# Two row buffers and seven raw slots, with six more wide tiles and a split expert sum, in a fused transformer layer

## The chip, the cores and the metric

The kernel runs on one core of one Trainium2 chip. The metric is the device time of one execution in microseconds; for the kernel before it is the median of three runs.

## The reference

One layer: a hybrid mixer (compressed, selected and window attention beside a gated linear recurrence), cross attention with a memory, and a layer of product-key experts, each with a residual and a layer norm. All is float32. The change lies in the expert layer:

```python
x2  = layer_norm(alpha * x1 + cross_attention(x1, mem))     # 256 tokens of 1024
q   = x2 @ wq                                                # 8 heads, two keys of 64 per head
s1, s2 = top 16 of each half's 128 sub-key scores            # per token and head
e   = the 16 best of the 16 x 16 sums: numbers of 16384 experts, gate = softmax(scores)
a   = gelu(down[e] . x2)                                     # down, up: 16384 rows of 1024
ff  = sum over the 128 chosen experts of gate * a * up[e]
out = layer_norm(alpha * x2 + ff)
```

## The kernel before, in words

**Everything before the experts** (some 300 us) is a stream of 75 weight tiles of 128 x 1024 (`N1` = 75). The expert layer then streams the whole tables: 128 tiles of `down` and 128 of `up`, each 128 x 1024 floats (512 KB), whatever experts are chosen. Float32 is done with the faster type fp32r: every operand is split in a high and a low part, and a product is high x high + high x low + low x high.

**Three stages move a weight tile.** SyncE loads tile n into a raw slot (line 720) as soon as TensorE has used the tile that held the slot; there are `RING` = 6 slots (two more early on and for the last tiles, `slot` at 295). ScalarE copies it into one of four high buffers (`split`, line 840), VectorE (GpSimd for the first 34) subtracts to get the low part in place (`rest`, line 1101). TensorE waits for the low part (`lo_wait`).

**The order is written out by hand.** `TABLE_ORDER` (360 to 409) is one list of named steps, down tile 0 to 127 and up tile 0 to 127, with all side work between them; every engine walks it in the same order and does its share of each step, so a wait of one step holds up all later steps on that engine. ScalarE and VectorE do, at down step j, the splits of tiles j+4 and j+3.

**Down.** Tile j gives H[:, j, :], the 128 experts' dot products for 256 - 32 = 224 tokens (`SD`), into one of six banks in turn (`down_bank`). The plain form has per 128 rows three matmuls of 224 columns (`three`, 1645 to 1647). The wide form, for the tiles in `WIDE` (36 to 121), has one of 448 columns, high x (high, low) side by side, and one of 224 (1990, 1992). Its two halves are then added: ScalarE copies the right half to H (1035), VectorE adds the left half two steps later (`add_low`, 1536, `SUM_LAG`), ScalarE applies the gelu three steps later (1038, `GELU_LAG`). A plain tile takes one gelu from the bank (1040). A bank is free for its next tile, or for up's chunks, when VectorE has added it (wide) or ScalarE has read it (plain): `bank_free`, 1971. Up tile 0 waits for the last down tile of each of its first six banks (line 2067).

**Gates.** For groups of 8 tokens VectorE builds one-hot tables (1518 to 1521) that TensorE multiplies (`gates`, 2011 and 2012) to spread the chosen gates over all experts; VectorE multiplies them into H (1531). In the down stage they come every second tile or so from tile 64 on. GpSimd saves and reloads part of the tables.

**Up.** Tile j's H is split into `act_two` (ScalarE 1083, VectorE 1623), four tiles ahead, and multiplied with the up tile in eight chunks of 128 output columns (`up_chunk`, 2050 and 2051), held in PSUM over all tiles. The last 8 tiles are done token-wise in `last` (2036), where the chunk sums are turned back (2040).

**The last 32 tokens are apart** (`APART`): the rows of their chosen experts are gathered, and they take no part in the wide matmuls. Each of 128 partitions stands for a token and a head; there are two sets of 16 tokens and 16 experts each. GpSimd gathers a 128 x 1024 tile of rows by index (an indirect DMA, line 806), five steps ahead of its use, into one of `ROWS` = 3 buffers in turn; it first waits until the row that lay in the buffer has been used (line 805). A `product` multiplies a down row with the token (VectorE 1543); a step later `dot` sums it on ScalarE (1045). `coef` makes gelu times gate. A `raise` adds an up row times its coefficient to `raised_x` (1566, 1569). `DOT_AT` and `RAISE_AT` say in which steps; `x_apart` are copies of the tokens' rows (copy_x, 776), `apart_w` the gates (820). At the end `last` adds `raised_x` with plain float32 matmuls against a 0/1 matrix `of_token` (2025), before the second half of the tokens; the norm and the output follow.

## Time and profile before

| | us |
|---|---|
| three runs | 1004.39, 1004.5, 1005.44; median 1004.5 |
| the profiled execution | 1006.37 |
| its span in the profile | 1004.6 |
| TensorE busy in the span | 989.7 |
| VectorE, ScalarE, GpSimd busy | 821.8, 557.2, 242.9 |

The profile is of one execution. Busy times of TensorE count overlapping matmuls once and their ends are modelled, so a busy TensorE may still be waiting for its weights. The prediction is made against the profiled execution's rows and then put on the median.

### The profile page before, as it was taken

The numbers are of one execution on the slowest core, as the hardware profiler recorded it, in microseconds if no ns is written. First come the engines' busy times: TensorE is split into PE (matmuls) and PEld (weight loads), VectorE is DVE, ScalarE is ACT, GpSimd is POOL, SyncE is SP. The second block draws the span as 40 slices with busy tenths as digits, with TensorE's granted clock in tenths as the row PEclk, the third lists the DMA queues.
The fourth block names the chain that finished last, engine by engine and source line by source line (L and its number), as shares of the span: only waits on it lengthen the run. The fifth ranks groups of instructions, "written<-read, shape, count | busy, mean of one in ns | idle before, by whom it ended". The sixth has DMA issues, their size and how long they took to land.

```text
span 1004.6 us, 18875 instructions
## 1 busy us (share of the span) xinstructions
PE 989.7 (99%) x7420; PEld 917.1 (91%) x7420; DVE 821.8 (82%) x1470; ACT 557.2 (55%) x970; POOL 242.9 (24%) x239
## 2 busy tenths in 40 slices
PE   9999999999999999998999999999999999999997
PEld 8988898898889999998999999999999999999984
DVE  5577766855959999986999999788989978788774
ACT  5555545455464546686666666544444457655560
POOL 3000000100057996236211120122212133222100
PEclk9999999999999999999999999999999999999999
DMA  9953334563355667899788888788888888989851
GB/s 316 379 177 103 106 105 147 180 224 103 127 163 171 192 197 222 275 316 302 254 282 278 278 270 272 238 278 289 276 289 274 297 282 290 313 306 316 299 187 42
DMA packets 67510, 236.46 MB, mean 235 GB/s; under 512 B 9312, under 2 KB 9872, under 8 KB 67040
## 3 DMA queue, kind: packets, MB, share of 16 engines
q1 hardware_dynamic: 49536, 178.28, 53.5%
q0 software_dynamic: 17312, 56.47, 16.8%
q8 instruction: 59, 0.97, 0.4%
q10 hardware_dynamic: 576, 0.52, 0.2%
q14 instruction: 27, 0.22, 0.1%
HBM read 224.72 MB, written 8.39 MB: 232 GB/s over the span
## 4 chain that ended last, share of the span: by engine, by line
PE 87%; DVE 8%; DMA 3%; ACT 1%; issue 1%; SPq 0%; DVEq 0%; ACTq 0%
PE psG L1645 9%; PE psG L1647 8%; PE psG L1646 8%; PE psG L2050 5%; PE psS L2050 5%; PE psT L2050 5%; PE psT L1990 4%; DVE lo L1101 3%; PE psG L1990 3%; PE psS L1990 3%; PE psO L2050 3%; PE psG L2051 2%; PE psS L2051 2%; PE psT L2051 2%; PE psT L1992 2%; PE psO L1645 2%
## 5 line engine op out<-in xcount | busy, mean ns | idle before, releaser
L840 ACT ACTIVATE hi<-raw 128x1024 fp32r<-128x1024 f32 x325 | 342.3, 1056 | 189.1 <-PE psO L1647 78.9
L1101 DVE TENSOR_TENSOR lo<-raw,hi 128x1024 fp32r<-128x1024 f32 x291 | 354.0, 1220 | 54.0 <-ACT hi L840 53.7
L769 POOL TENSOR_TENSOR lo<-raw,hi 128x1024 fp32r<-128x1024 f32 x34 | 84.3, 2486 | 97.4 <-ACT hi L840 96.8
L1645 PE MATMUL psG<-b_two,hi 128*128 128x224 f32 (+1 forms) x352 | 98.8, 281 | 0.4 <-ACT hg_t L873 0.4
L1647 PE MATMUL psG<-b_two,lo 128*128 128x224 f32 (+1 forms) x352 | 97.3, 276 | 0.0
L1646 PE MATMUL psG<-b_two,hi 128*128 128x224 f32 (+1 forms) x352 | 97.3, 276 | 0.0
L1623 DVE TENSOR_TENSOR act_two<-H,act_two 128x224 fp32r<-128x224 f32 x128 | 49.3, 388 | 50.0 <-ACT act_two L1083 49.4
L2050 PE MATMUL psG<-act_two,hi 128*128 128x448 f32 x240 | 84.8, 384 | 0.0
L2050 PE MATMUL psS<-act_two,hi 128*128 128x448 f32 x240 | 82.6, 375 | 0.0
L2050 PE MATMUL psT<-act_two,hi 128*128 128x448 f32 x240 | 82.5, 375 | 0.0
L1990 PE MATMUL psT<-b_two,hi 128*128 128x448 f32 x240 | 77.2, 378 | 0.0
L806 POOL DMA_INDIRECT rows<-in_up,expert x32 | 42.5, 1327 | 136.7 <-PE psO L1647 62.9
L1990 PE MATMUL psS<-b_two,hi 128*128 128x448 f32 x224 | 72.3, 379 | 0.6 <-DVE lo L1101 0.6
L1990 PE MATMUL psG<-b_two,hi 128*128 128x448 f32 x224 | 72.2, 378 | 0.0
L1645 PEld LDWEIGHTS psG<-b_two,hi 128*128 128x128 f32 x352 | 67.6, 192 | 2.1 <-issue 2.0
L1646 PEld LDWEIGHTS psG<-b_two,hi 128*128 128x128 f32 x352 | 67.6, 192 | 0.1
L1647 PEld LDWEIGHTS psG<-b_two,lo 128*128 128x128 f32 x352 | 67.6, 192 | 0.0
L2051 PE MATMUL psG<-act_two,lo 128*128 128x224 f32 x240 | 63.7, 265 | 0.0
L2051 PE MATMUL psS<-act_two,lo 128*128 128x224 f32 x240 | 63.6, 265 | 0.0
L2051 PE MATMUL psT<-act_two,lo 128*128 128x224 f32 x240 | 63.6, 265 | 0.0
L1992 PE MATMUL psT<-b_two,lo 128*128 128x224 f32 x240 | 63.4, 264 | 0.0
L806 POOL DMA_INDIRECT rows<-in_down_rows,expert x32 | 44.0, 1374 | 71.0 <-ACT rows L1045 33.4
(407 smaller groups left out, 2774.4 us busy)
## 6 DMA issues: line engine op xcount, KB each, us to landing
raw<-in_down SPq DMA_DIRECT2D x128, 512.0 KB, 4.5
raw<-in_up SPq DMA_DIRECT2D x128, 512.0 KB, 5.0
raw<-in_w_stream SPq DMA_DIRECT2D x73, 512.0 KB, 4.1
one_kept<-one POOLq DMA_DIRECT2D x28, 256.0 KB, 4.9
one<-one_kept POOLq DMA_DIRECT2D x28, 256.0 KB, 5.1
w<-in_w SPq DMA_DIRECT2D x4, 512.0 KB, 12.6
x_apart<-x POOLq DMA_DIRECT2D x24, 64.0 KB, 5.7
xT<-in_xT SPq DMA_DIRECT2D x4, 256.0 KB, 5.4
```

The lines of the kernel that those rows point to most:

```text
L769: pool.tensor_tensor(lo[slot(n)][:], raw[slot(n)][:], hi[hi_slot(n)][:].bitcast(FP32), ALU.subtract)\
L806: pool.indirect_dma_start(rows[j % ROWS][:], None, a["down_rows" if use == "product" else "up"], bass.IndirectOffsetOnAxis(expert[:, q // ...
L840: act.activation(hi[hi_slot(n)][:], raw[slot(n)][:], ACT.Copy).then_inc(hi_done, 1)
L1101: dve.tensor_tensor(lo[slot(n)][:], raw[slot(n)][:], hi[hi_slot(n)][:].bitcast(FP32), ALU.subtract)\
L1623: dve.tensor_tensor(act_two[act_slot(j)][:, 1, :], H[:, j, :], act_two[act_slot(j)][:, 0, :].bitcast(FP32), ALU.subtract)\
L1645: pe.matmul(out, hi_l, hi_r, start=start, stop=False)
L1646: pe.matmul(out, hi_l, lo_r, start=False, stop=False)
L1647: return pe.matmul(out, lo_l, hi_r, start=False, stop=stop)
L1990: pe.matmul(out.rearrange("p (b n) -> p b n", b=2)[:, :, 0:SD], wh[:, k, :], b_two[:, :, k, 0:SD], start=k == 0, stop=False)
L1992: mm = pe.matmul(out[:, S:S + SD], wl[:, k, :], b_hi[:, k, 0:SD], start=False, stop=k == KD - 1)
L2050: pe.matmul(out[:, 0:2 * SD], hi[s][:, cut], two[:].rearrange("p a n -> p (a n)"), start=st, stop=False)
L2051: mm = pe.matmul(out[:, 0:SD], lo[slot(n)][:, cut], two[:, 0, :], start=False, stop=end)
```

## The change

One more raw slot and one row buffer less. `WIDE` runs to the last down tile, and the additions and gelus that lag behind it are done in up step 0. The steps of the products from the twelfth on are moved (all of the first set by step 80, all of the first 24 by step 112). The second copy of the token rows is made at the start, the gate weights are fetched in eight pieces from step 50. The sum `raised_x` is split into high and low (up steps 82 and 114), and `last` adds it with fp32r matmuls against all 128 tokens' columns. Some buffers lie elsewhere. Left out of the diff: one assertion, and four new semaphores.

```diff
@@ -80,3 +80,3 @@
 LAST = 8
-RING = 6
+RING = 7
 GATE_SCALE = 2.0 ** 15
@@ -251,4 +251,4 @@
 DECODE = 8
-WIDE = list(range(36, 122))
-DOT_AT = ([44 + 2 * q for q in range(11)] + [67 + 4 * q for q in range(13)]
+WIDE = list(range(36, E_TILES))
+DOT_AT = ([44 + 2 * q for q in range(11)] + [66, 70, 74, 77, 80] + [84 + 4 * q for q in range(8)]
           + [E_TILES + 61 + 2 * q for q in range(8)])
@@ -256,4 +256,5 @@
 COEF_AT = [DOT_AT[SPAN * i + SPAN - 1] + 3 for i in range(SETS)]
+SPLIT_AT = [E_TILES + 82, E_TILES + 114]
 X_USE = [0] * SPAN + [1] * 8 + [2] * 8
-X_AT, WEIGHTS_AT = (E_TILES + 57, 58), 62
+X_AT, WEIGHTS_AT = E_TILES + 57, 50
 USE = sorted([(at, "product", q) for q, at in enumerate(DOT_AT)] + [(at, "raise", q) for q, at in enumerate(RAISE_AT)])
@@ -261,3 +262,3 @@
 GATHER_AHEAD = 5
-ROWS = 3
+ROWS = 2
 WIDE_CHUNKS, SWITCH = 6, 60
@@ -277,6 +278,6 @@
     out = []
-    for j in range(E_TILES):
+    for j in range(E_TILES + GELU_LAG):
         if j - GELU_LAG in WIDE:
             out.append(j - GELU_LAG)
-        if j not in WIDE:
+        if j < E_TILES and j not in WIDE:
             out.append(j)
@@ -350,6 +351,8 @@
     out += [("dot", q) for when, what, q in USE if what == "product" and when == at - 1]
-    if at in X_AT:
-        out.append(("copy_x", 2 - X_AT.index(at)))
-    if at == WEIGHTS_AT:
-        out.append(("weights", 0))
+    if at == X_AT:
+        out.append(("copy_x", 2))
+    if 0 <= at - WEIGHTS_AT < PH:
+        out.append(("weights", at - WEIGHTS_AT))
+    if at in SPLIT_AT:
+        out.append(("split_raised", SPLIT_AT.index(at)))
     if at in COEF_AT:
@@ -471,5 +474,5 @@
         late_at = place["at"]
-        route_s = sb("route_s", [P, PH * NT, 2 * NK], at=R_at + 108 * 1024)
-        place["at"] = R_at + 76 * 1024
-        x_apart = [sb(f"x_apart{i}", [P, D], at=R_at + (152, 213, 80)[i] * 512) for i in range(3)]
+        route_s = sb("route_s", [P, PH * NT, 2 * NK], at=R_at + 104 * 1024)
+        place["at"] = R_at + 72 * 1024
+        x_apart = [sb(f"x_apart{i}", [P, D], at=R_at + (144, 213, 80)[i] * 512) for i in range(3)]
         X_H = -(-46 * 1024 // (SD * 4))
@@ -511,3 +514,2 @@
         apart_w = sb("apart_w", [P, SETS, TOPK])
-        of_token = sb("of_token", [P, 3 * SPAN])
         raised_x = [sb(f"raised_x{i}", [P, D], at=at) for i, at in enumerate((B_at + 8192 + 4 * SD * 4, R_at + 36 * 1024))]
@@ -515,2 +517,8 @@
         part_x = sb("part_x", [P, KD - WIDE_CHUNKS, SD], at=R_at + 44 * 1024)
+        raised_hi = [sb(f"raised_hi{i}", [P, D], F32R, at=R_at + (56 + 4 * i) * 1024) for i in range(SETS)]
+        raised_lo = [sb(f"raised_lo{i}", [P, D], F32R, at=at)
+                     for i, at in enumerate((B_at + 8192 + 4 * SD * 4, R_at + 36 * 1024))]
+        of_token = sb("of_token", [P, P + SPAN], at=R_at + 64 * 1024)
+        of_token_r = sb("of_token_r", [P, P + SPAN], F32R, at=R_at + 65 * 1024)
+        RAISED_H = -(-66 * 1024 // (SD * 4))
         TURNED_H = -(-(48 * 1024 + KD * SD * 4) // (SD * 4))
@@ -792,2 +802,3 @@
             copy_x(0)
+            copy_x(1)
             pool.wait_ge(expert_ready, 1)
@@ -809,4 +820,3 @@
                 elif what == "copy_x":
-                    if j == 2:
-                        pool.wait_ge(act_lo, X_H)
+                    pool.wait_ge(act_lo, X_H)
                     copy_x(j)
@@ -818,5 +828,4 @@
                         own = slice(P - APART + i * SPAN, P - APART + (i + 1) * SPAN)
-                        for h in range(PH):
-                            pool.dma_start(apart_w[h * SPAN:(h + 1) * SPAN, i, :], chosen_s[own, PH + h, :])\
-                                .then_inc(apart_w_in, 16)
+                        pool.dma_start(apart_w[j * SPAN:(j + 1) * SPAN, i, :], chosen_s[own, PH + j, :])\
+                            .then_inc(apart_w_in, 16)
                 elif what == "gates" and j + 1 < GROUPS:
@@ -1027,2 +1036,7 @@
 
+            def gelu_sum(j):
+                if j in WIDE:
+                    act.wait_ge(h_sum, WIDE.index(j) + 1)
+                    act.activation(H[:, j, :], H[:, j, :], ACT.Gelu).then_inc(h_out, 1)
+
             act.wait_ge(const_in, 16 * 5)
@@ -1035,5 +1049,3 @@
                         act.activation(H[:, j, :], src[:, S:S + SD], ACT.Copy).then_inc(h_low, 1)
-                    if j - GELU_LAG in WIDE:
-                        act.wait_ge(h_sum, WIDE.index(j - GELU_LAG) + 1)
-                        act.activation(H[:, j - GELU_LAG, :], H[:, j - GELU_LAG, :], ACT.Gelu).then_inc(h_out, 1)
+                    gelu_sum(j - GELU_LAG)
                     if j not in WIDE:
@@ -1062,2 +1074,10 @@
                     act.activation(turned_x[:, j, :], chunk_bank(j)[:, SD:2 * SD], ACT.Copy).then_inc(fold_low, 1)
+                elif what == "split_raised":
+                    if j == 0:
+                        act.wait_ge(act_lo, RAISED_H)
+                    act.wait_ge(raised, SPAN * (j + 1))
+                    act.activation(raised_hi[j][:], raised_x[j][:], ACT.Copy).then_inc(raised_high, 1)
+                    if j == SETS - 1:
+                        act.wait_ge(of_token_ready, 1)
+                        act.activation(of_token_r[:], of_token[:], ACT.Copy).then_inc(of_token_out, 1)
                 elif what == "turn_query":
@@ -1084,2 +1104,5 @@
                 elif what == "up" and j + DEPTH < E_TILES - LAST:
+                    if j == 0:
+                        for late in range(GELU_LAG):
+                            gelu_sum(E_TILES - GELU_LAG + late)
                     split(UP + j + DEPTH)
@@ -1548,6 +1571,2 @@
                     dve.wait_ge(apart_w_in, 16 * PH * SETS)
-                    step(dve.memset(of_token[:], 0.0))
-                    step.wait()
-                    step(dve.tensor_reduce(of_token[:, SPAN:2 * SPAN], ident[:].rearrange("p (h t) -> p t h", t=SPAN),
-                                           AX.X, ALU.add))
                 dve.wait_ge(apart_gelu, i + 1)
@@ -1572,2 +1591,13 @@
 
+            def split_raised(i):
+                if i == 0:
+                    dve.wait_ge(act_hi, RAISED_H)
+                    step(dve.memset(of_token[:], 0.0))
+                    step.wait()
+                    dve.tensor_reduce(of_token[:, P - SPAN:P], ident[:].rearrange("p (h t) -> p t h", t=SPAN),
+                                      AX.X, ALU.add).then_inc(of_token_ready, 1)
+                dve.wait_ge(raised_high, i + 1)
+                dve.tensor_tensor(raised_lo[i][:], raised_x[i][:], raised_hi[i][:].bitcast(FP32), ALU.subtract)\
+                    .then_inc(raised_low, 1)
+
             def fold(c):
@@ -1592,2 +1622,4 @@
                     raise_rows(j)
+                elif what == "split_raised":
+                    split_raised(j)
                 elif what == "fold":
@@ -1595,2 +1627,5 @@
                 elif what == "up":
+                    if j == 0:
+                        for late in range(SUM_LAG):
+                            add_low(E_TILES - SUM_LAG + late)
                     if j + 3 < E_TILES - LAST:
@@ -2021,8 +2056,10 @@
                     if t == 1:
-                        pe.wait_ge(raised, APART)
+                        pe.wait_ge(raised_low, SETS)
+                        pe.wait_ge(of_token_out, 1)
                         for i in range(SETS):
+                            own = of_token_r[:, (SETS - 1 - i) * SPAN:(SETS - 1 - i) * SPAN + P]
                             for c in range(2):
-                                pe.matmul(psT[P - APART:P, c * 512:(c + 1) * 512],
-                                          of_token[:, (SETS - 1 - i) * SPAN:(SETS - 1 - i) * SPAN + APART],
-                                          raised_x[i][:, c * 512:(c + 1) * 512], start=i == 0, stop=i == SETS - 1)
+                                half = slice(c * 512, (c + 1) * 512)
+                                pe.matmul(psT[:, half], own, raised_hi[i][:, half], start=i == 0, stop=False)
+                                pe.matmul(psT[:, half], own, raised_lo[i][:, half], start=False, stop=i == SETS - 1)
                     for columns in ((0, 1),) if t == 0 else ((0,), (1,)):
```

## Rows read from the trace of the kernel before

**Rows 1.** The page: the span, and the chain that ended last by engine.
```profile
span 1004.6 us, 18875 instructions
...
PE 87%; DVE 8%; DMA 3%; ACT 1%; issue 1%; SPq 0%; DVEq 0%; ACTq 0%
```

**Rows 2.** Stretches: us, then busy us of each engine, clock, DMA share, GB/s.
```profile
460.00:480.00 20.00, 17.12 (x134) 15.78 (x133) 16.34 (x22) 15.40 (x32) 12.97 (x20) 1.00 0.84 276
480.00:560.00 80.00, 78.92 (x673) 73.44 (x672) 79.49 (x123) 53.43 (x101) 14.79 (x22) 1.00 0.84 276
860.00:940.00 80.00, 80.00 (x512) 76.36 (x511) 66.26 (x83) 43.76 (x68) 22.04 (x17) 1.00 0.90 310
```

**Rows 3.** The chain that ended last, in order of time: start, us, what.
```profile
459.42 10.73 DMA raw<-in_down
...
470.17 1.07 ACT hi L840
```

**Rows 4.** Timeline of TensorE at 475: start, us, instruction, idle before, releaser.
```profile
475.64 0.20 PE L2011 MATMUL psO<-one,one 128*128 128x64 f16 x1 [2.26 <-DVE one L1521]
```

**Rows 5.** The chain's end: last token tiles, matmuls of 512 columns.
```profile
967.71 11.16 PE psS L2036 x48
...
980.65 3.55 PE psT L2025 x8
```

**Rows 6.** Timeline of TensorE: down tile 122, up tile 0, its fifth chunk.
```profile
631.02 0.35 PE L1645 MATMUL psG<-b_two,hi 128*128 128x224 f32 x1
...
647.18 0.37 PE L2050 MATMUL psG<-act_two,hi 128*128 128x448 f32 x1
...
648.43 0.37 PE L2050 MATMUL psT<-act_two,hi 128*128 128x448 f32 x1
```

**Rows 7.** Timeline of ScalarE: the last gelu of a wide tile.
```profile
639.33 0.39 ACT L1038 ACTIVATE H<-H 128x224 f32<-128x224 f32 x1 [1.09 <-PE psS L1647]
```

**Rows 8.** Timeline of VectorE: act 2 and act 3 at the seam.
```profile
648.99 0.69 DVE L1623 TENSOR_TENSOR act_two<-H,act_two 128x224 fp32r<-128x224 f32 x2 [1.73 <-ACT act_two L1083]
```

**Rows 9.** Timeline of GpSimd's queue, 390 to 480 us.
```profile
394.49 7.62 POOL L797 DMA_DIRECT2D expert<-expert_tok  x16 [8.37 <-DVE expert_tok L1604]
...
423.45 0.98 POOL L806 DMA_INDIRECT rows<-in_down_rows,expert  x1 [0.30 <-issue]
428.33 1.29 POOL L806 DMA_INDIRECT rows<-in_down_rows,expert  x1 [3.90 <-ACT rows L1045]
...
454.62 3.93 POOL L776 DMA_DIRECT2D x_apart<-x  x8
...
470.15 7.72 POOL L820 DMA_DIRECT2D apart_w<-chosen_s  x16
```

**Rows 10.** Timeline of VectorE: the second and the eleventh product.
```profile
425.03 1.22 DVE L1543 TENSOR_TENSOR rows<-rows,x_apart 128x1024 f32<-128x1024 f32 x1
...
472.71 1.22 DVE L1543 TENSOR_TENSOR rows<-rows,x_apart 128x1024 f32<-128x1024 f32 x1
```

**Rows 11.** Line 806 alone, 423 to 448 us: issue to landing of six gathers.
```profile
DMA to landing us min/median/max: 6.5/7.8/10.7
```

**Rows 12.** Line 806, 478 to 610 us: twelve gathers.
```profile
DMA to landing us min/median/max: 5.4/6.0/8.0
```

**Rows 13.** Line 806, 854 to 934 us: sixteen gathers.
```profile
DMA to landing us min/median/max: 5.7/7.5/8.7
```

**Rows 14.** Line 806, 825 to 850 us: five gathers.
```profile
DMA to landing us min/median/max: 7.4/8.4/9.1
```

**Rows 15.** Timeline of ScalarE: end of the first sum of the dense up stretch.
```profile
827.34 0.18 ACT L1045 ACTIVATION_READ_ACCUMULATOR rows<-rows 128x1 f32 x1
```

**Rows 16.** Timeline of VectorE: seventh product of that stretch, and the split behind it.
```profile
854.23 1.22 DVE L1543 TENSOR_TENSOR rows<-rows,x_apart 128x1024 f32<-128x1024 f32 x1
...
855.66 1.22 DVE L1101 TENSOR_TENSOR lo<-raw,hi 128x1024 fp32r<-128x1024 f32 x1
```

**Rows 17.** Timeline of TensorE: up tile 77 begins.
```profile
859.54 0.38 PE L2050 MATMUL psG<-act_two,hi 128*128 128x448 f32 x1
```

More of the change, by code:

```diff
@@ L485, in build @@
         picked_e = sb("picked_e", [P, 2, PH * NT, TOPK // 2, 2 * TOPK], F16)
-        assert place["at"] <= R_at + 108 * 1024
+        assert place["at"] <= R_at + 104 * 1024
         place["at"] = late_at
@@ L662, in build @@
             sem("expert_ready"), sem("products"), sem("dots_done"), sem("apart_gelu"), sem("raised"))
+        raised_high, raised_low, of_token_ready, of_token_out = (
+            sem("raised_high"), sem("raised_low"), sem("of_token_ready"), sem("of_token_out"))
         expert_in, apart_w_in = sem("expert_in"), sem("apart_w_in")
```

## The prediction

> **What bounds the kernel now.** I read the page first: TensorE is counted busy nearly all of the span, and the chain that ended last runs through it for 87% [rows 1]. So a microsecond counts only if TensorE works less or waits less. The busy times of stretches say where it waits: 2.88 us (20 - 17.12) between 460 and 480, and 1.08 more up to 560, at full granted clock [rows 2]. The chain tells why: one load of a raw weight tile took 10.73 us, then ScalarE split it, then VectorE [rows 3]; VectorE was so late that TensorE stood 2.26 us for a one-hot table [rows 4]. From there to 560 VectorE is busy 79.49 of 80 us [rows 2]: a product added there is paid. Elsewhere TensorE never waits for long, so there I look only for work that it loses and for waits that are new.
>
> **The last two token tiles.** The eight matmul passes that add the experts' rows to the output take 3.55 us on the chain, while matmuls of 512 columns in the split type take 11.16 / 48 = 0.2325 us each [rows 5]. The change has eight of that kind: 1.86, so **-1.7**. For it ScalarE copies and VectorE subtracts a tile of 1024 columns twice, at up steps 82 and 114: about 1.07 us, as the split in [rows 3], and 1.22 us, as an operation on two such tiles in [rows 10], each, and some 0.5 us for the clearing and summing that move there. VectorE waits for ScalarE first, and behind it stands the split of the activations for the tile four steps on, some 10 us away; between 860 and 940 VectorE is idle 13.7 us and ScalarE 36 [rows 2], and at step 114 no gathers are left. Cost 0; without that cover about 2.5 us each.
>
> **Six more wide down tiles.** Tiles 122 to 127 in the three-matmul form lasted 647.18 - 631.02 = 16.16 us, 2.69 each [rows 6]. A wide tile has eight pairs of a 448- and a 224-column matmul; four such pairs of the up stage start in 648.43 - 647.18 = 1.25 us, so eight are 2.50. Six tiles save 6 x 0.19 = **-1.1**. The six copies on ScalarE and six additions on VectorE fall where ScalarE waits for TensorE anyway [rows 7]: 0, but for the last ones.
>
> **The seam.** Now tiles 126 and 127 free their banks only when VectorE has added their halves, and VectorE does so in up step 0, behind the two activation splits "act 2" and "act 3". Those waited for ScalarE and ran from 648.99 to 649.68 [rows 8], after TensorE had already begun up tile 0 at 647.18 [rows 6]. ScalarE gets one more gelu before them, 0.30 us in the pitch of such a pair (0.39 by itself) [rows 7], so act 3 ends near 649.9; the addition for tile 126, another 0.38, ends at 650.3. Up tile 0 wants that bank at 648.43 [rows 6]: TensorE stands about 1.9 us. Tile 127's bank follows 0.3 us later, just as TensorE arrives. Nothing after it is idle enough on TensorE to give this back: **+1.9**. This part alone costs more than the wide tiles save.
>
> **Copies and gate weights moved.** Filling the second copy of the token rows (eight DMAs, 3.93 us of GpSimd's queue at 454.62) goes to the start of the stage, in front of a wait of 8.37 us for the expert list [rows 9]: 0 there, and 512 KB leave the crowded stretch in which the late load fell. Without that wait the first gather, and with it the dense stretch, would start 4 us later. The sixteen small DMAs of the gate weights (7.72 us in one block) become eight pairs of about 1 us in steps 50 to 57, each behind a gather that GpSimd has just issued; the next gather waits longer than that for a buffer. Cost 0.
>
> **Seven raw slots** let SyncE ask for each load one tile, 2.5 us, earlier. That pays only where a load was late, the stall of [rows 3, 4], and it is counted in the next step: whatever is late next decides it.
>
> **Two row buffers.** In the dense stretches (down steps 44 to 64, up steps 61 to 75) a gathered row is used every second tile, so two rows are due every four tiles, 10.03 us. With two buffers a gather waits for ScalarE's sum of the row two before it. The trace shows the parts of that loop: a product starts at 425.03 [rows 10], its sum releases a gather at 428.33 [rows 9], 3.30 us. Then comes the landing. So the loop is 3.30 us plus the landing, and with 0.05 us for the hand-over it keeps up only while a row lands within about 6.7 us. Medians: 7.8 us in the dense down stretch of now [rows 11], 6.0 where rows are asked for every four tiles [rows 12], 7.5 where one is asked for every two tiles in the late up stage [rows 13], 8.4 in the dense up stretch [rows 14]. Three gathers no longer overlap and the copy has left, which speaks for less than 7.8; the pace stays that of [rows 13]. I take **7.4**, and keep 6.0 and 8.4 as ends.
>
> Down stretch: the first sum lets a gather go at 423.45 [rows 9], now that of the third row, which is there at 430.9; each further pair takes 3.30 + 7.45 = 10.75, so the eleventh product starts at 430.9 + 4 x 10.75 = 473.9, against 472.71 now, which was late for the other reason [rows 10]: +1.2. The twelfth product moves from step 67 to 66, ahead of the next one-hot that TensorE waits for: another 1.1 us. Against that, later products leave the steps that also build a one-hot (83 and 87), and the clearing of the small table leaves this stage; I take half of the 1.08 us of [rows 2] back. Sum **+1.8**: the stall keeps its place and changes its cause. At 7.8 it is +3.8, at 8.4 +6.8; at 6.0 all 3.96 us of waits but half a microsecond go, -3.5.
>
> Up stretch: the first sum ends at 827.52 [rows 15], its gather goes out at 828.3, the third row is there at 835.7 and the seventh product starts at 857.2, against 854.23; the split behind it ended at 856.88 [rows 16] and TensorE took it up at 859.54 [rows 17], 2.66 to spare. **+0.3**; at 8.4 it is +3.3, at 6.0 nothing. The raises that follow have no ScalarE pass (1.07 as in [rows 3]) in their loop: 2.2 + 7.5 = 9.7 us a pair, still within 10.03: 0.
>
> **Sum.** -1.7 - 1.1 + 1.9 + 1.8 + 0.3 = +1.2 us. The profiled execution took 1006.37 us (span 1004.6), 1.9 above the median of the three runs shown, 1004.5; I put the sum on both: 1007.6 for such an execution, **1005.7** for the median. About 0.2% of this kernel, 2.0 us, can be told from no change.
>
> **Rivals.** *The row loop sets the pace (slower).* If landings stay as long as the dense rows of now, the loop takes 11.1 us or more for 10.03 us of tiles. From 7.5 us up the loss reaches 2.0 us; at 7.8 it is -0.9 for the first three terms, +3.8 and about +1.5: +4.4, **1008.9**. For it: [rows 11, 14] are what these very gathers take, and the slowest of a chain of five counts. Against it: the copy is out of the way and fewer gathers overlap.
>
> *The second buffer is never missed (faster).* If landings fall to [rows 12], the seventh slot and the moved copy take away the stall: -0.9 - 3.5 = -4.4, **1000.1**; the point from which it is seen is a landing below 6.8 us. For it: every late load of the stretch lies around the copy, and the gathers there are the longest. Against it: 6.0 was seen at half the pace.
> The Trainium skill, "DMA: Bandwidth & Descriptors", section "Anatomy of one DMA — SWDGE (gpsimd) path", gives such a transfer about 2.0 us plus its bytes at 436 GB/s, an estimate of 3.2 us for 512 KB; by it this rival would hold with 3 us to spare. The trace disagrees: no gather in the four groups landed in less than 5.4 us [rows 11 to 14].
>
> *The seam costs nothing.* If VectorE could add tiles 126 and 127 before act 2 and act 3, the sum would be -0.7, **1003.8**. Against it: the order on that queue is written out, and [rows 8] show it waiting.
>
> **How the numbers follow.** Between landings of 6.8 and 7.5 us the result is within 0.2%; my 7.4 lies there, near the upper edge: 0.37 for the forecast, with the free seam in it (0.07). Above: 0.36. Below: 0.27. The range takes in landings from 6.6 to 7.9 in both stretches, 1001.0 to 1010.0; the ends 6.0 and 8.4 are left out.
>
> **What would show it.** Right: the last expert matmuls in 1.9 us; TensorE waiting near 2 us for VectorE in the psT banks of up tile 0; gathers of the dense steps released by ScalarE's sums, 10 to 11 us apart in pairs; VectorE waiting for a row's landing before the eleventh product; raw loads no longer ahead of ScalarE's split there. Wrong: rows landing in 6 us with TensorE gapless from 440 to 560, or a seam without a gap.

## The result, and the profile after

The changed kernel took 1008.54 us (median of six runs, 1004.41 to 1011.41) against 1004.97 for the kernel before in the same session: a ratio of 1.0034, 95% interval 1.002 to 1.0047. It is slower, by more than the 0.2% that can be told. Run once more later, it took 1007.76 (nine runs, 1005.03 to 1010.51), ratio 1.0027 (1.001 to 1.0043). The runs lie within 7 us; those of the kernel before lay within 2 in the first session (six runs) and within some 5 in the later ones (14 to 35 runs).

The profiled execution took 1008.84 us, span 1006.7, against 1006.37 and 1004.6. The page of the changed kernel: span, busy times of the first two engines, and the chain that ended last.

```profile
span 1006.7 us, 18796 instructions
...
PE 988.6 (98%) x7372; PEld 916.6 (91%) x7372; DVE 826.0 (82%) x1478; ACT 561.9 (56%) x979; POOL 243.9 (24%) x239
...
PE 77%; DVE 12%; DMA 7%; ACT 2%; issue 2%; SPq 0%; DVEq 0%; POOLq 0%
```

Beside [rows 1], the chain runs through TensorE for 77% instead of 87%, and DMA went from 3 to 7%. The chain of the stretch from 423 to 475 us names those transfers (start, us, what):

```profile
by line: DMA rows<-in_down_rows,expert 68.9%; DVE rows L1566 11.9%; ACT rows L1057 8.9%; issue 7.4%; DVE lo L1124 2.3%; DVE one L1541 1.2%; DVE same L1542 0.7%; POOLq L816 0.1%; DVE one L1544 0.1%
...
433.54 8.59 DMA rows<-in_down_rows,expert
442.13 0.02 issue
442.15 1.24 DVE rows L1566
443.39 0.02 issue
443.41 1.16 ACT rows L1057 x2
...
445.36 7.75 DMA rows<-in_down_rows,expert
...
471.52 1.23 DVE rows L1566
```

That is the loop of two buffers: gather, product, sum, next gather; from 433.54 to 445.36 it took 11.82 us for four tiles that TensorE could do in 10.03. The stretches beside [rows 2], and one more (columns as there):

```profile
460.00:480.00 20.00, 19.47 (x150) 18.25 (x148) 17.41 (x23) 15.69 (x30) 6.74 (x7) 1.00 0.91 316
480.00:560.00 80.00, 78.74 (x671) 73.31 (x670) 79.52 (x121) 53.94 (x101) 15.68 (x22) 1.00 0.83 276
860.00:940.00 80.00, 78.62 (x500) 74.53 (x499) 67.78 (x86) 45.67 (x70) 22.73 (x15) 1.00 0.89 302
...
649.66:653.07 3.41, 3.41 (x27) 3.21 (x26) 3.03 (x6) 1.34 (x2) 0.55 (x1) 0.50 0.58 213
```

Between 460 and 480 TensorE now works 2.35 us more; after 860 it loses 1.38 where it lost nothing; and behind the seam the granted clock stood at 0.50 for 3.41 us, that is at 1.2 GHz instead of 2.4. TensorE's timeline at the seam (where the down tiles end and up tile 0 begins), at up tile 79, and its waits from 820 to 870 us (for, by: us in total, times, longest):

```profile
646.57 0.27 PE L2088 MATMUL psS<-act_two,lo 128*128 128x224 f32 x1
648.50 0.47 PE L2087 MATMUL psT<-act_two,hi 128*128 128x448 f32 x1 [1.67 <-DVE H L1559]
```

```profile
868.38 0.47 PE L2087 MATMUL psG<-act_two,hi 128*128 128x448 f32 x1 [1.26 <-DVE lo L1124]
```

```profile
PE psG L2087 <- DVE lo L1124: 1.7, 2, 1.3
```

The first line with a wait is the bank of down tile 126; the second is the split queued on VectorE behind the eighth product of the up stretch. That product, which now waits for its row, in VectorE's timeline of the changed kernel and of the kernel before:

```profile
865.66 1.23 DVE L1566 TENSOR_TENSOR rows<-rows,x_apart 128x1024 f32<-128x1024 f32 x1 [2.29 <-DMA rows<-in_down_rows,expert]
```

```profile
860.49 1.22 DVE L1543 TENSOR_TENSOR rows<-rows,x_apart 128x1024 f32<-128x1024 f32 x1
```

The end of the chain, beside [rows 5]:

```profile
971.61 11.16 PE psS L2073 x48
...
984.55 0.23 PE psT L2063
984.78 0.23 PE psT L2064
...
986.41 5.61 PE psT L2073 x24
```

Eight matmuls from 984.55 to 986.41: 1.86 us.

Where the time went is read best by subtracting the starts of the same TensorE tile in two timelines: its first matmul in each kernel, less that in the kernel before (us). The last row is the first output matmul of the second token tile. The columns to the right are the experiments that follow, by their numbers: 10, 1, 3, 4, 5 and 6.

| tile | changed | changed again | early additions | three rows | two rows, six slots | three rows, early additions | one operation, early additions |
|---|---|---|---|---|---|---|---|
| down 121 | -0.77 | -0.04 | +0.77 | -1.36 | +0.05 | -2.71 | -3.89 |
| up 0 | -1.82 | -1.07 | -0.27 | -2.40 | -0.99 | -3.75 | -4.93 |
| up 2 | +1.72 | +0.92 | -0.21 | -0.41 | +1.00 | -3.70 | -4.88 |
| up 61 | +1.38 | +0.59 | +0.04 | -0.65 | +2.12 | -3.60 | -5.20 |
| up 85 | +3.89 | +2.82 | +0.21 | -0.65 | +4.10 | -3.60 | -5.32 |
| output | +2.12 | +1.04 | -1.57 | -2.43 | +2.33 | -5.39 | -7.24 |

From down 121 to up 0 lie the wide tiles (-1.03 to -1.05 in each column), from up 0 to up 2 the seam, from up 61 to up 85 the dense up stretch, from there to the output the expert matmuls (-1.8 to -1.9). With two buffers and six slots TensorE also stood 1.20 us for ScalarE at up tile 60, which no other column has.

### The profile page after: what moved, and what is told of

Same layout as the page of the kernel before. It is cut to its first block, busy times and chain, and to the rows that moved or that the text cites. A ratio compares the mean times of both kernels' runs of the same rounds, so it can differ in the third digit from the quotient of the medians.

```text
span 1006.7 us, 18796 instructions
## 1 busy us (share of the span) xinstructions
PE 988.6 (98%) x7372; PEld 916.6 (91%) x7372; DVE 826.0 (82%) x1478; ACT 561.9 (56%) x979; POOL 243.9 (24%) x239
## 4 chain that ended last, share of the span: by engine, by line
PE 77%; DVE 12%; DMA 7%; ACT 2%; issue 2%; SPq 0%; DVEq 0%; POOLq 0%
PE psG L1680 8%; PE psG L1681 8%; PE psG L1682 8%; DMA rows<-in_down_rows,expert 6%; PE psG L2087 5%; PE psT L2087 5%; PE psS L2087 4%; DVE lo L1124 4%; PE psT L2025 2%; PE psG L2088 2%; PE psT L2088 2%; PE psS L2088 2%; DVE rows L1566 2%; PE psO L2087 2%; PE psS L2025 2%; PE psG L2025 2%
## 5 line engine op out<-in xcount | busy, mean ns | idle before, releaser
L1124 DVE TENSOR_TENSOR lo<-raw,hi 128x1024 fp32r<-128x1024 f32 x291 | 353.7, 1219 | 41.9 <-ACT hi L849 41.4
L1680 PE MATMUL psG<-b_two,hi 128*128 128x224 f32 (+1 forms) x336 | 94.3, 281 | 0.4 <-ACT hg_t L882 0.4
L1681 PE MATMUL psG<-b_two,hi 128*128 128x224 f32 (+1 forms) x336 | 92.8, 276 | 0.0
L1682 PE MATMUL psG<-b_two,lo 128*128 128x224 f32 (+1 forms) x336 | 92.8, 276 | 0.0
L2025 PE MATMUL psT<-b_two,hi 128*128 128x448 f32 x256 | 82.4, 378 | 0.7 <-DVE lo L1124 0.7
L817 POOL DMA_INDIRECT rows<-in_up,expert x32 | 45.1, 1410 | 140.8 <-DVE raised_x L1588 66.1
L2025 PE MATMUL psG<-b_two,hi 128*128 128x448 f32 x240 | 77.4, 378 | 0.1
L2025 PE MATMUL psS<-b_two,hi 128*128 128x448 f32 x240 | 77.3, 378 | 0.0
L2027 PE MATMUL psT<-b_two,lo 128*128 128x224 f32 x256 | 67.5, 264 | 0.0
L1680 PEld LDWEIGHTS psG<-b_two,hi 128*128 128x128 f32 x336 | 64.5, 192 | 2.1 <-issue 2.0
L1681 PEld LDWEIGHTS psG<-b_two,hi 128*128 128x128 f32 x336 | 64.5, 192 | 0.1
L1682 PEld LDWEIGHTS psG<-b_two,lo 128*128 128x128 f32 x336 | 64.5, 192 | 0.0
L2027 PE MATMUL psG<-b_two,lo 128*128 128x224 f32 x240 | 63.3, 264 | 0.0
```

Source lines behind the costliest of these rows:

```text
L817: pool.indirect_dma_start(rows[j % ROWS][:], None, a["down_rows" if use == "product" else "up"], bass.IndirectOffsetOnAxis(expert[:, q // ...
L1124: dve.tensor_tensor(lo[slot(n)][:], raw[slot(n)][:], hi[hi_slot(n)][:].bitcast(FP32), ALU.subtract)\
L1680: pe.matmul(out, hi_l, hi_r, start=start, stop=False)
L1681: pe.matmul(out, hi_l, lo_r, start=False, stop=False)
L1682: return pe.matmul(out, lo_l, hi_r, start=False, stop=stop)
L2025: pe.matmul(out.rearrange("p (b n) -> p b n", b=2)[:, :, 0:SD], wh[:, k, :], b_two[:, :, k, 0:SD], start=k == 0, stop=False)
```

## The experiments

All keep what the change does but for the edit shown. Line numbers are those of each kernel's own profile.

**1. Additions before act 2** (two row buffers, seven slots).

```diff
 elif what == "act":
+    if j == 2:
+        for late in range(SUM_LAG):
+            add_low(E_TILES - SUM_LAG + late)
     dve.wait_ge(act_hi, j + 1)
...
 elif what == "up":
-    if j == 0:
-        for late in range(SUM_LAG):
-            add_low(E_TILES - SUM_LAG + late)
```

> Edit: everything of the changed kernel, but VectorE adds the halves of down tiles 126 and 127 before the activation splits act 2 and act 3 and not behind them. My theory (the late additions cost the 1.67 us gap of TensorE at up tile 0 and, through it, the 3.41 us of half clock that follow): the gap and the drop are both gone, up tile 2 starts as far behind down tile 127 as in the kernel before (the 3.54 us between tile 0 and tile 2 come back), about 1005.0 us against 1008.5, equal to the kernel before within 0.2%. Rival (the additions only hide the next late thing, act 2 or the split of up tile 3): the gap shrinks by under 1 us and the clock still falls, 1007.5 or more. Second rival (the clock falls there for another reason): the gap goes, the 3.4 us at half clock stay, 1006.6.

Measured: 1004.87 us (12 runs), ratio 0.9994 (0.9984 to 1.0005). The timeline of VectorE in this kernel, at the seam:

```profile
647.67 0.68 DVE L1559 TENSOR_TENSOR H<-psT,H 128x224 f32<-128x224 f32 x2
649.00 0.69 DVE L1658 TENSOR_TENSOR act_two<-H,act_two 128x224 fp32r<-128x224 f32 x2 [0.66 <-ACT act_two L1103]
```

The two additions now fill time in which VectorE waited for ScalarE. TensorE has no wait there, the clock stays at 1.00, and up 0 to up 2 is +0.06 us against +3.54. The theory holds; this execution also lost only 0.17 us in the up stretch, of which experiment 10 has more.

**2. The wide form ends at tile 121.**

```diff
-WIDE = list(range(36, E_TILES))
+WIDE = list(range(36, 122))
```

> Edit: everything of the changed kernel, but the wide form ends at tile 121 as before, so ScalarE alone frees the banks of tiles 122 to 127. My theory: the six tiles take 1.05 us more, the seam's 3.54 us go, about 1006.0 us; no granted clock below 1 after 645 us. Rival (the seam is not the reason, the row buffers are): 1 us slower than the changed kernel, 1009.5.

Measured: 1006.6 us (12 runs), ratio 1.001 (0.9994 to 1.0025). From down 121 to up 2 it lost and gained nothing (+0.33 at each). The seam is gone with the six tiles, as the theory has it. After 645 us the clock stays at 1.00 up to 990, as expected. This execution had its stretch of half clock earlier, far from the seam, behind a wait of 2.63 us for a one-hot table (timeline and stretches of this kernel):

```profile
475.62 0.20 PE L2047 MATMUL psO<-one,one 128*128 128x64 f16 x1 [2.63 <-DVE one L1544]
```

```profile
475.88:479.29 3.41, 3.41 (x24) 3.19 (x21) 2.96 (x5) 1.34 (x2) 1.54 (x2) 0.50 0.63 199
```

**3 and 4. Three row buffers and six slots; two row buffers and six slots.** Addresses move by 4 KB as they were before; the second hunk below is in the first of the two kernels only.

```diff
-RING = 7
+RING = 6
...
-ROWS = 2
+ROWS = 3
```

> Edit: three row buffers and six raw slots again, all else of the changed kernel. My theory (with two buffers a landing of 8 to 9 us sits in the loop): the 2.4 us that TensorE lost between up tiles 75 and 79 come back, the eighth product of that stretch no longer waits for a landing; in the down stretch the late raw load comes back with up to 1.2 us; about 1006.5 us (1005.5 to 1007.5). Rival (the seventh slot is what keeps the down stretch whole, and the rows would be late anyway): the up stretch stays as it is and the stall before 475 us returns in full, 1010 us or more. Second rival (the copy moved to the start has cured the late load by itself): all of 2.4 us and nothing lost, 1006.0 or less, with no wait of TensorE over 1 us between 460 and 490.

> Edit: six raw slots again, two row buffers as in the changed kernel (the freed 4 KB lie unused). It asks what the seventh slot does by itself. My theory (it pays only where a load was late, and the moved copy already relieves that place): between 0 and 1 us slower than the changed kernel, 1008.5 to 1009.5; the row loop is untouched, so up tiles 75 to 79 still lose 2.4 us. Rival (the seventh slot carries the down stretch): a raw load near 460 us is late again and TensorE stands 2 us or more there, 1010.5 or more. Second rival (an earlier load collides with the gathers and lengthens their landings): faster than the changed kernel, under 1007.5, with the median landing at 825 to 850 us below 7.8 us instead of 8.3.

Measured: 1003.92 us with three buffers (12 runs, ratio 0.9992, 0.9983 to 1.0001), 1009.18 with two (12 runs, ratio 1.0038, 1.0025 to 1.005). With six slots in both, the third buffer alone is worth 5.3 us. I had expected less of it: 1003.92 lies 1.6 us below the range that I expected, and the second rival's time came (1006.0 or less), though not its sign, for TensorE still stood 2.00 us for a one-hot table up to 480.74 us. The kernel with two buffers came as my theory had it. With two buffers in both, the seventh slot is worth 0.6 to 1.4 us (1009.18 against 1008.54 and 1007.76), less than the runs of one kernel spread, so its worth in time is not shown. What the slot does is seen on ScalarE, whose waits for raw loads from 430 to 480 us were, in the kernel before, with three buffers and six slots, and with two and six:

```profile
ACT hi L840 <- DMA raw<-in_down: 8.9, 6, 3.7
```

```profile
ACT hi L849 <- DMA raw<-in_down: 7.1, 6, 2.3
```

```profile
ACT hi L849 <- DMA raw<-in_down: 3.3, 3, 1.4
```

With seven slots no such line is left: what ScalarE waits for there in the changed kernel is the product.

```profile
ACT rows L1057 <- DVE rows L1566: 6.6, 5, 2.7
```

Both kernels keep the seam's gap, 1.67 us of wait and 2.0 us from up 0 to up 2, at full clock. So the 3.54 us of the first profile were 1.99 that come every time and 1.55 of half clock that came with that execution.

**5. Three row buffers, six slots, additions before act 2** (the edits of 1 and 3 together).

> Edit: three row buffers, six raw slots, and VectorE adds tiles 126 and 127 before act 2; all else of the changed kernel. My theory (the seam's gap of 2.0 us and the row loop are two separate costs and add up): 2.0 us less than the kernel with three buffers and the late additions (1003.9), about 1001.9 us, a ratio of 0.997 to the kernel before, with the savings of the wide tiles (1.05) and of the expert matmuls (1.7) kept whole. Rival (the stall before 480 us, still 2.0 us with six slots, swallows what is gained, or VectorE is late for act 2 instead): 1003 or more.

Measured: 1001.41 us (6 runs, 1000.33 to 1001.8), ratio 0.9962 (0.995 to 0.9974): 2.5 us below experiment 3, so the two repairs add up. TensorE's longest wait from 423 to 480 us was 0.7 us.

**6. Product and sum in one operation** (two row buffers, seven slots, additions before act 2). ScalarE's pass goes; in its place, not shown below, ScalarE waits in two down steps (82 and 121) until VectorE has made the sums.

```diff
-dve.tensor_tensor(rows[r % ROWS][:], rows[r % ROWS][:], x_apart[X_USE[k]][:], ALU.mult)
-    .then_inc(products, 1)
+dve.scalar_tensor_tensor(out=rows[r % ROWS][:], in0=rows[r % ROWS][:], scalar=1.0,
+                         in1=x_apart[X_USE[k]][:], op0=ALU.mult, op1=ALU.mult,
+                         accum_out=dots[:, k // SPAN, k % SPAN:k % SPAN + 1]).then_inc(dots_done, 1)
```

> Edit: two row buffers and seven raw slots, additions before act 2, and product and sum of a gathered row are one operation of VectorE with an accumulated sum, so ScalarE's pass of 1.1 us is gone and a buffer is free after some 1.3 us instead of 3.3. My theory (the loop of two buffers is 3.3 us plus the landing, against 10.03 us per pair): the loop becomes 1.3 plus the landing and holds up to landings of 8.7 us; gathers of the dense steps go out within 1.5 us of the product's start, TensorE has no wait over 0.5 us for VectorE's split between up tiles 70 and 80, and the stall of the down stretch shrinks under 1 us; about 1001.5 us (1000.5 to 1003) against 1004.9 for the same kernel with ScalarE's sums. Rival (landings are long because the gathers compete with the raw loads, and the buffers hardly matter): the gathers go out earlier and land later, 1004 or more. Second rival (the operation with the sum takes longer than 1.22 us, on an engine that is 99% busy there): slower by 11 times that difference in the down stretch.

Measured: 1000.0 us (5 runs, 999.1 to 1000.44), ratio 0.9955 (0.9941 to 0.9968): 4.9 us below experiment 1 by the medians, 3.9 by the two ratios, and the lowest median of all. The groups of VectorE that use a row, in this kernel and in the changed one (busy, mean ns; then idle time before them):

```profile
L1563 DVE SCALAR_TENSOR_TENSOR rows<-rows,x_apart 128x1024 f32<-128x1024 f32 x32 | 38.9, 1216 | 5.5 <-DMA rows<-in_down_rows,expert 5.5
...
L1563 DVE DVE_READ_ACCUMULATOR rows<-rows,x_apart 128x1 f32 x32 | 2.6, 81 | 0.0
```

```profile
L1566 DVE TENSOR_TENSOR rows<-rows,x_apart 128x1024 f32<-128x1024 f32 x32 | 39.0, 1219 | 20.4 <-DMA rows<-in_down_rows,expert 20.4
```

The sum costs VectorE 81 ns a row and saves ScalarE 1.24; the second rival's price is 0.08 us. The Trainium skill, "VectorE: DVE Perf Modes", section "Two Vector instructions with no wait between them", says that an operation with an accumulator output is two instructions, the main one and a read of the accumulator; the trace agrees, 32 of each. VectorE's waiting for rows fell from 20.4 to 5.5 us over the kernel. The loop, on VectorE's and GpSimd's timelines of this kernel:

```profile
438.14 1.22 DVE L1563 SCALAR_TENSOR_TENSOR rows<-rows,x_apart 128x1024 f32<-128x1024 f32 x1
439.28 0.08 DVE L1563 DVE_READ_ACCUMULATOR rows<-rows,x_apart 128x1 f32 x1
...
448.03 1.21 DVE L1563 SCALAR_TENSOR_TENSOR rows<-rows,x_apart 128x1024 f32<-128x1024 f32 x1
```

```profile
440.17 1.20 POOL L817 DMA_INDIRECT rows<-in_down_rows,expert  x1 [1.78 <-DVE rows L1563]
...
450.05 1.20 POOL L817 DMA_INDIRECT rows<-in_down_rows,expert  x1 [0.84 <-PE psG L2026]
```

A gather goes out 2.0 us after its product starts (3.30 before; I had expected 1.3 to 1.5), and the next one, at 450.05, is released by TensorE's step and no longer by the buffer: the pace is TensorE's again. Rows landed later in the down stretch (median 7.9 us from 423 to 475, against 7.2 in the changed kernel), as the rival had it, but that cost nothing: TensorE has no wait from 430 to 560 us nor from 820 to 870.

**7. Only the one operation** (additions late, as changed), **and the one operation with three buffers and six slots.**

> Edit: the changed kernel with one thing altered: product and sum of a gathered row are one operation of VectorE (the additions of tiles 126 and 127 stay late, as in the changed kernel). My theory (the row loop and the seam are the only two costs of the change and add up): the seam's 2.0 us on top of the kernel with both repairs (1000.0), about 1002.0 us (1001.5 to 1003), that is some 6 us below the changed kernel; the runs lie within 2 us of each other, unless the clock falls behind the seam's gap in some of them, which adds 1.6. Rival (the two are one chain: with the rows early the additions are early too): 1000.5 or less.

> Edit: three row buffers and six raw slots, the additions before act 2, product and sum in one operation of VectorE. My theory (the operation pays because it shortens the loop of two buffers; three buffers already had room, and what they lack is the seventh slot): between 1000.7 and 1001.7 us against 1001.4 with ScalarE's sums, and ScalarE still waits 3 us or more in all for raw loads between 430 and 480. Rival (it pays because it takes 1.1 us per row from ScalarE, whatever the buffers): 1000.0 or less, as with two buffers and seven slots.

Measured: 1001.61 us (7 runs, 1001.41 to 1003.3; ratio 0.9969, 0.9958 to 0.9981) and 1000.59 (5 runs; ratio 0.9954, 0.994 to 0.9967). The first is the changed kernel with one edit, 6 to 7 us faster; the seam's 2.0 us are back in its tile starts (up 0 -4.52, up 2 -2.54). The second lies between theory and rival, 0.1 us below the theory's range; ScalarE waited 7.7 us in all for raw loads there, as the theory had it. With three buffers the operation is worth 0.8 us, with two 4.9 (3.9 by the ratios). So most of what it gives is the loop; the 0.8 is near the noise.

**8. The up stretch spread** (with experiment 1): five tiles per pair of products instead of four.

```diff
-          + [E_TILES + 61 + 2 * q for q in range(8)])
+          + [E_TILES + 58 + 5 * q // 2 for q in range(8)])
...
-X_AT, WEIGHTS_AT = E_TILES + 57, 50
+X_AT, WEIGHTS_AT = E_TILES + 52, 50
```

> Edit: two row buffers, seven raw slots, additions before act 2, and the last eight products are five up tiles per pair apart (steps 58 to 75) instead of four (61 to 75); the third copy of the token rows starts five steps earlier. My theory (in the up stretch the loop needs 11 to 12 us for 10.03 us of tiles in some executions): with 12.5 us per pair no landing under 9 us is missed; TensorE has no wait over 0.3 us between up tiles 60 and 85, and the median falls by 0.5 to 1.5 us from 1004.9 to about 1004.0. Rival (the up stretch costs nothing on the median, since two of three executions with two buffers showed less than 0.3 us there): 1004.9, no difference.

Measured: 1008.52 us (6 runs), ratio 1.0028 (1.0014 to 1.0041): a miss, by a side effect. GpSimd's timeline, and TensorE's, in this kernel:

```profile
793.94 3.87 POOL L786 DMA_DIRECT2D x_apart<-x  x8
797.80 0.57 POOL L799 DMA_DIRECT2D one<-one_kept  x1
803.45 1.84 POOL L817 DMA_INDIRECT rows<-in_down_rows,expert  x1 [5.07 <-DVE raised_x L1588]
805.28 0.57 POOL L799 DMA_DIRECT2D one<-one_kept  x1
```

```profile
808.59 0.21 PE L2046 MATMUL psO<-one,one 128*128 128x64 f16 x1 [4.99 <-issue]
```

With the first product three steps earlier, its gather waits on GpSimd until 803.45 for a buffer that a raise still holds, and behind it stands the reload of a one-hot table, which TensorE needs: 4.99 us. From up 61 to up 85 it lost nothing, and between 820 and 880 TensorE has no wait, as the theory had it; but experiment 1 lost nothing there in its profile either, so this run alone proves little.

**9. The second copy of the token rows in down step 58 again** (with experiment 5).

```diff
 copy_x(0)
-copy_x(1)
...
+if at == 58:
+    out.append(("copy_x", 1))
```

> Edit: three row buffers, six raw slots, additions before act 2, and the second copy of the token rows is made in down step 58 again, as in the kernel before (the gate weights stay in eight pieces). My theory (the 512 KB of the copy in the crowded stretch made a raw load land 3 to 5 us late, which I priced at nothing): a raw load near 458 us takes over 9 us again, ScalarE waits over 3 us for it at a time, about 1003 us (1002.4 to 1004) against 1001.4. Rival (the gain of that stretch comes from the products moved to other steps): 1001.4, no raw load over 8 us.

Measured: 1002.98 us (11 runs), ratio 0.9975 (0.9964 to 0.9986), 1.6 us above experiment 5 by the medians and 1.3 by the ratios, whose intervals overlap. The time agrees with the theory; its picture does so in part. Raw loads asked for from 445 to 470 us landed in a median of 7.2 us (6.2 to 8.4) against 5.6 (4.8 to 6.7) in experiment 5: slower, but none over 9. No wait of ScalarE for a raw load was over 1.8 us in the profiled execution, but they were more, and down tile 121 began 0.5 us later (the waits of experiment 5 first, then of this kernel, 430 to 480 us):

```profile
ACT hi L849 <- DMA raw<-in_down: 4.2, 5, 1.2
```

```profile
ACT hi L851 <- DMA raw<-in_down: 6.4, 7, 1.8
```

**10. The changed kernel once more.**

> Edit: none; the changed kernel once more, on the chip and with the runs of the kernel before that the last kernels had. It asks which of the three losses of its first profile come in every execution. My theory: the gap at the seam (1.67 us, 2.0 us in the starts of the tiles) comes every time; the half clock behind it and the 2.4 us between up tiles 70 and 79 come in some only, so the runs spread over 6 us or more, around 1007.5 us (1006.5 to 1008.5), and the runs of the same kernel with one operation per row stay within 2 us. Rival (the first profile shows what always happens): all three again, 1008.5, runs within 2 us of each other.

Measured: 1007.76 us, as expected, with runs over 5.5 us, a little less than I had expected. TensorE's waits from 640 to 900 us:

```profile
PE psT L2087 <- DVE H L1559: 1.7, 1, 1.7
PE psG L2087 <- DVE lo L1124: 1.7, 1, 1.7
```

The seam's gap is there again, with the clock at 1.00 behind it; the up stretch lost 2.23 us (first profile 2.51). Over the five profiles with two buffers, ScalarE's sums and products every second tile, that loss was 2.51, 2.23 (changed kernel), 1.98 (experiment 4), 0.25 (2) and 0.17 (1); with three buffers, or the one operation, none lost over 0.1. The two sets of runs with one operation and two buffers span 1.3 and 1.9 us.

## Why the prediction was right or wrong

The forecast, 1005.7 and no change, did not come; the measured 1008.54 and 1007.76 lie in the range, where the first rival stood with 1008.9: the row loop sets the pace. The rival had the cause, but that its number came so near is in part luck: it put 3.8 us on the down stretch, which lost nothing, and 1.5 on the up stretch, which lost 2.51 and 2.23. Term by term:

- **Expert matmuls, -1.7:** right. 1.86 us in eight matmuls; the splits behind them cost nothing.
- **Wide tiles, -1.1:** right, -1.03 to -1.05 in every profile that has them.
- **Seam, +1.9:** right in size and cause: 1.98 or 1.99 us from up 0 to up 2 in the four profiles with late additions where the clock held. By the medians, taking it away gave 3.7 and 2.9 us (experiment 1 against the changed kernel, twice), 2.5 (5 against 3) and 1.6 (6 against the first of 7). What I did not price is the clock: where it fell behind the gap, 1.55 us more.
- **Copy and gate weights, 0:** wrong. I named the copy's 512 KB as traffic in the crowded stretch and then put nothing down for moving it; with three buffers it was worth some 1.5 us (experiment 9), of which the profiles show 0.5 at down tile 121.
- **Down stretch, +1.8:** too high: -0.77 and -0.04 in the changed kernel's two profiles, and +0.77, +0.33 and -0.74 in those of experiments 1, 2 and 8, whose down stretch is the same. The loop was as I described it, 3.2 us plus the landing, in the very order of the chain shown above, and the eleventh product waited for its row. But its landings were 8.59, 7.75, 5.63 and 6.29 us, a mean of 7.07 for my 7.4, and the first row was there 0.6 us early, so it began at 471.52 and not at 473.9; TensorE's wait of [rows 4] fell from 2.26 to 0.53 us. With three buffers the same stretch gained 1.36 and 2.71 (experiments 3 and 5). So two buffers did cost some 2 us there, against a gain from copy and steps that I had set too low; the errors nearly cancelled.
- **Up stretch, +0.3:** the step that failed. I took 7.4 for the landing, against the 8.4 of [rows 14], because fewer gathers would overlap. They landed in 7.1 to 8.8, median 8.3, from 825 to 850 us: as before. And I followed the chain only to the seventh product; the eighth is later on the pair chain, at 865.66 against 860.49 before, with landings of 7.79, 8.83 and 8.72 us ahead of it, and the split behind it is what TensorE waited for from 867.12. My end of 8.4 gave +3.3; 2.51 and 2.23 were measured. In the second profile the larger part, 1.83 us, came at up tile 73 already, behind the fifth product.
- **Raises, 0:** right; from 854 to 934 rows landed in a median of 6.7 us.
- **Seven slots:** right that they remove late loads, which were not what ended last any more.

The Trainium skill, "DMA: Bandwidth & Descriptors", section "Anatomy of one DMA — SWDGE (gpsimd) path", by which the estimate was 3.2 us a gather, would have made two buffers enough. The trace disagrees: third against second buffer was worth 5.3 us here, and no gather of the dense stretches in any profile landed in less than 4.4.

The spans of the two profiles of the changed kernel are 2.1 and 1.0 us longer than that of the kernel before, while the medians differ by 3.6 and 2.4: the profiled execution of the kernel before was itself 1.4 us above its median in the first session.

Why the same up stretch lost some 2 us in three executions and 0.25 or less in two can be followed on GpSimd's and VectorE's timelines. All five ask for the rows of the third and fourth product 8.2 and 13.2 us after up tile 61 begins. From its gather to the fifth product it then took 8.8, 8.8 and 9.3 us in the three that lost (in the order of experiment 10), and 7.9 and 6.5 in the two others; the eighth product began 44.9, 43.4 and 43.5 us after up tile 61, against 41.9 in both others and 41.1 in the kernel before. What stays open: why the landings differ from execution to execution; and what, if anything, the one operation gives with three buffers beyond the noise.

## What to carry to other kernels

A buffer taken from a chain of gather, use and release must be priced as a loop: time from use to release plus landing, times the number of turns, followed to the last consumer of the stretch, with the landings of the same stretch and not of a calmer one. Where the loop is too long, shorten the use before adding a buffer: one operation instead of two on two engines with the slot that it left free, gave somewhat more than the third buffer (1000.0 against 1001.4 us). And when work lags behind its tile, look where it stands in the next stage's queue: two short additions behind two waits cost 2.0 us, ahead of them nothing.

## What the hardware showed that was not expected

TensorE's clock fell to 0.50 for 3.41 us behind waits of 1.67 us (changed kernel) and 2.63 (experiment 2), and at the end of one of 4.99 (experiment 8). It held behind 2.26 us in the kernel before, 2.0 in experiment 3, and 1.67 in experiments 3, 4, 7 and 10. So the length of the wait does not settle it: the same wait at the same place did it once in five profiles. In the changed kernel the fall cost 1.55 us.

GpSimd's time to issue one gather is not constant: from 815 to 852 us its median is 1.88 us in all ten profiles with ScalarE's sums and 1.48 in all three with the one operation. It does not follow the landings: 1.48 goes with medians of 6.5 us (experiment 6) and 7.9 (experiment 7, three buffers), 1.88 with 8.3 (changed kernel) and 7.4 (experiment 1). Why it goes with the operation stays open.
